# Down and cross output products in plain fp32 on 64 columns, with staging copies on ScalarE

**Profiler page.** One profiled execution on the slowest core, in us unless ns is written; L12 is line 12 of the kernel. 1 busy time (PEld: TensorE's weight loads), 2 busy tenths in 40 slices (PEclk: granted clock), 3 DMA queues, 4 the chain that ended last, 5 costly groups with the idle time before them and its releaser, 6 DMA issues.

```text
span 793.0 us, 9880 instructions; the slowest of 8 cores (786.2 to 793.0 us)
## 1 busy us (share of the span) xinstructions
PE 725.3 (91%) x3507; PEld 581.1 (73%) x3507; DVE 516.7 (65%) x974; ACT 426.0 (54%) x751; POOL 130.7 (16%) x85
## 2 busy tenths in 40 slices
PE   4999999979999899999997998979979998699994
PEld 3888787868646799878786844779858886577773
DVE  5995664593365526136459166569898867599997
ACT  4434464675253433346467354366687464478773
POOL 0876232002031055413200220000000000000000
PEclk9999999998999999999998899989989787678887
DMA  8842122122022053203344304766697998799990
GB/s 243 125 143 81 47 74 80 54 81 77 1 48 52 0 146 105 79 30 80 81 103 113 91 1 122 210 208 183 159 301 234 294 285 254 224 270 289 282 280 22
DMA packets 73490, 110.03 MB, mean 139 GB/s; under 512 B 7150, under 2 KB 37858, under 8 KB 73442
## 3 DMA queue, kind: packets, MB, share of 16 engines
q1 hardware_dynamic: 73442, 109.41, 49.9%
HBM read 109.13 MB, written 0.26 MB: 138 GB/s over the span
## 4 chain that ended last, share of the span: by engine, by line
PE 58%; DVE 22%; ACT 10%; issue 7%; DMA 0%; DVEq 0%; ACTq 0%
PE psum L625 37%; DVE w_lo L1472 7%; ACT w_hi L1064 5%; PE psum L865 2%; PE psum L589 2%; PE psum L867 2%; PE psum L759 2%; PE psum L654 2%; PE psum L819 2%; PE psum L656 2%; PE psum L655 2%; PE psum L818 2%; PE psum L765 1%; PE psum L839 1%; DVE stage L2007 1%
## 5 line engine op out<-in xcount | busy, mean ns | idle before, releaser
L2231 POOL TENSOR_TENSOR w_lo<-w_raw,w_hi 128x1024 fp32r<-128x1024 f32 (+3 forms) x43 | 99.6, 2337 | 276.6 <-ACT w_hi L1064 276.6
L625 PE MATMUL psum<-a_hl,w_hi 128*128 128x512 f32 (+2 forms) x480 | 140.7, 380 | 2.8 <-DVE a_hl L1530 2.8
L625 PE MATMUL psum<-w_hi,a_hl 128*128 128x512 f32 (+2 forms) x432 | 134.6, 393 | 2.4 <-DVE a_hl L1530 2.4
L625 PEld LDWEIGHTS psum<-w_hi,a_hl 128*128 128x128 f32 x432 | 94.5, 233 | 13.9 <-POOL w_lo L2231 1.8
L625 PEld LDWEIGHTS psum<-a_hl,w_hi 128*128 128x128 f32 x480 | 89.5, 195 | 18.8 <-DVE a_hl L1530 2.3
L625 PE MATMUL psum<-a_hl,w_lo 128*128 128x512 f32 (+2 forms) x240 | 90.8, 378 | 0.0
L625 PE MATMUL psum<-w_lo,a_hl 128*128 128x512 f32 (+2 forms) x216 | 84.6, 392 | 0.0
L1064 ACT ACTIVATE w_hi<-w_raw 128x1024 fp32r<-128x1024 f32 (+3 forms) x72 | 71.7, 1026 | 15.4 <-DMA w_raw<-in_w_in 9.8
L625 PEld LDWEIGHTS psum<-w_lo,a_hl 128*128 128x128 f32 x216 | 50.3, 233 | 5.1
L625 PEld LDWEIGHTS psum<-a_hl,w_lo 128*128 128x128 f32 x240 | 46.8, 195 | 7.6
L865 PE MATMUL psum<-w_hi,own_hl 128*128 128x512 f32 x96 | 45.3, 472 | 3.4 <-DVE own_hl L1528 1.9
(11 more groups left out here) (353 smaller groups left out, 1522.6 us busy)
## 6 DMA issues: line engine op xcount, KB each, us to landing
w_raw<-in_w_in SPq DMA_DIRECT2D x33, 512.0 KB, 4.9
w_raw<-in_w_out SPq DMA_DIRECT2D x14, 512.0 KB, 4.8
a_raw<-in_w_gate_up SPq DMA_DIRECT2D x26, 256.0 KB, 8.9
w_late<-in_w_gate_up SPq DMA_DIRECT2D x16, 256.0 KB, 8.2
w_late<-in_w_down SPq DMA_DIRECT2D x8, 512.0 KB, 11.9
w_more<-in_w_in SPq DMA_DIRECT2D x7, 512.0 KB, 7.6
w_ffn<-in_w_gate_up SPq DMA_DIRECT2D x14, 256.0 KB, 8.5
w_raw<-in_w_in SPq DMA_DIRECT2D x7, 448.0 KB, 4.7
```

The lines of the kernel that those rows point to most:

```text
L625: ins = nc.tensor.matmul(ps, lhs, rhs, start=(first and k == 0 and i == 0), stop=(final and k == total - 1 and i == 2))
L2231: g.tensor_tensor(w_lo[:, u % HRING, 0:kk * n_], raw_view(u), w_hi[:, u % HRING, 0:kk * n_].bitcast(F32), ALU.subtract).then_inc(sems["w_s ...
```

**Old kernel.**

| what | value |
|---|---|
| time, median of 3 runs | 793.88 us (793.27 to 794.57) |
| profiled execution, its own time | 795.06 us |
| its span, slowest core | 793.0 us |
| PE busy | 725.3 us (91%) |
| DVE busy | 516.7 us (65%) |
| ACT busy | 426.0 us (54%) |
| POOL busy | 130.7 us (16%) |
| DMA, mean over the span | 139 GB/s |

**Computes.**

```python
# cross attention: o is (512, 512)
o = jnp.einsum('bhsm,bmhd->bshd', p, v.astype(jnp.float32)).astype(c.dtype)
return o.reshape(B, S, MEM_W) @ w_o              # w_o_cross: 512 x 1024
...
f = rmsnorm_2(h, g_ffn[l])
gt, up = jnp.split(f @ w_gate_up[l], 2, axis=-1) # w_gate_up: 1024 x 5632
h = h + (jax.nn.silu(gt) * up) @ w_down[l]       # w_down: 2816 x 1024
...
return rmsnorm_2(h, g_final)
```

**Modification.** The products with `w_o_cross` (`oc`) and `w_down` (`dn`) go through a new `direct_product`: the raw fp32 weight is streamed against the plain fp32 rows, 64 stationary columns, with even k-tiles into partitions 0 to 63 of the sum and odd ones into 64 to 127. Their weight units are neither rounded nor split, take no place in the rings of six, and free their raw buffers when TensorE has used them. The rows (`yc`, `f_prod`) aren't split either; `f_prod` gets three buffers in place of `f_hl`'s two. The copies to `stage` in the feed-forward layer move from VectorE to ScalarE. Two semaphores are merged into one (`head_rs`).

```diff
+HALVES = (slice(0, OWN), OWN_ROWS)
+DIRECT = ('dn', 'oc')
...
+    direct = {u for key, ids in blocks.items() if key[0] in DIRECT for u, _ in ids}
+    split_units = [u for u in range(n_units) if u not in direct]
+    turn_of = {u: i for i, u in enumerate(split_units)}
+
+    def ring_row(u):
+        return turn_of[u] % HRING
+
+    def ring_before(u):
+
+        return split_units[turn_of[u] - HRING] if turn_of[u] >= HRING else None
...
-        free.append((slot, ("w_split", u), last_unit))
+        free.append((slot, ("w_used" if u in direct else "w_split", u), last_unit))
...
+        def direct_product(key, lhs, wait, ps=None, first=True, final=True):
+
+            if ps is None:
+                ps = take(key)
+            total = sum(kk for _, kk in blocks[key])
+            k = 0
+            for u, kk in blocks[key]:
+                pe.wait_ge(*done("w_raw", u))
+                raw = raw_view(u).rearrange("p (k n) -> p k n", k=kk)
+                pe.wait_ge(*done(*wait))
+                for j in range(kk):
+                    ins = nc.tensor.matmul(ps[HALVES[j % 2], :], lhs(k), raw[:, j, :], start=(first and k < 2),
+                                           stop=(final and k >= total - 2), skip_group_check=True)
+                    k += 1
+                done_units[0] += 1
+                if k < total:
+                    ins.then_inc(sems["w_used"], pe.mark("w_used"))
+                    c.marks[("w_used", u)] = c.marks[("w_used",)]
+            ins.then_inc(sems["psum_ready"], ready(key))
+            c.marks[("w_used", u)] = c.marks[("psum_ready",) + key]
...
         for b in range(2):
-            own_product(("oc", b), lambda k: yc_hl[:, k], wait=lambda k: ("yc_split",))
+            direct_product(("oc", b), lambda k: yc[:, k, :], ("yc",))
...
-                own_product(("dn", i, b), lambda k: f_hl[:, i % 2, k], wait=lambda k: ("f_split", i), ps=sums[b],
-                            first=(i == 0), final=(i == FFN - 1))
+                direct_product(("dn", i, b), lambda k: f_prod[:, i % 3, k, :], ("f_prod", i), ps=sums[b],
+                               first=(i == 0), final=(i == FFN - 1))
...
 # ScalarE
         ps = bank_of("cpv")
-        nc.scalar.activation(yc_hl[:, :, 0, :], own_tiles(ps), ACT.Copy).then_inc(sems["yc_hi"], act.mark("yc_hi"))
+        nc.scalar.activation(yc[:, :, :], own_tiles(ps), ACT.Copy).then_inc(sems["yc"], act.mark("yc", frees=("cpv",)))
         own_norm("ffn", (("oc", 1), HRING))
+
+        def put_on_stage(i, look):
+
+            ps = bank_of("gu", i, look=look)
+            before = staged[staged.index(("gu", i)) - STAGES]
+            act.wait_ge(sems["psum_ready"], at("psum_ready", "T", *before))
+            nc.scalar.activation(stage_of(("gu", i)), ps, ACT.Copy).then_inc(sems["staged_act"],
+                act.mark("staged_act", i, frees=("gu", i)))
+            c.marks[("staged", "gu", i)] = c.marks[("staged_act", i)]
+
+        put_on_stage(0, HRING - 1)
         for i in range(FFN):
             look = 2 if i >= FFN - 2 else HRING - 1
+            if i + 1 < FFN:
+                put_on_stage(i + 1, look)
             ps = bank_of("T", "gu", i, look=look)
             if i > 0:
                 act.wait_ge(sems["f_prod"], at("f_prod", i - 1))
             nc.scalar.activation(f_silu[:, :, :], own_tiles(ps, 2), ACT.Silu).then_inc(sems["f_silu"],
                 act.mark("f_silu", i, frees=("T", "gu", i)))
             round_past(("T", "gu", i), look + 1)
-            act.wait_ge(sems["f_prod"], at("f_prod", i))
-            if i >= 2:
-                act.wait_ge(sems["psum_ready"], at("psum_ready", "dn", i - 2, 1))
-            nc.scalar.activation(f_hl[:, i % 2, :, 0, :], f_prod[:, :, :], ACT.Copy).then_inc(sems["f_hi"],
-                act.mark("f_hi", i))
...
 # VectorE
-        ps = bank_of("cpv")
-        dve.wait_ge(sems["yc_hi"], at("yc_hi"))
-        split_lo(("yc_split",), yc_hl[:, :, 1, :], own_tiles(ps), yc_hl[:, :, 0, :], frees=("cpv",))
         own_norm(("oc",), "ffn")
-        put_on_stage(("gu", 0))
         for i in range(FFN):
             if i + 1 < FFN:
-                put_on_stage(("gu", i + 1), look=2 if i + 2 == FFN else None)
+                lo_past(("gu", i + 1), 2 if i + 2 == FFN else None)
             look = (2 if i == FFN - 2 else 1) if i >= FFN - 2 else LOOK_DVE_OWN
             ps = bank_of("T", "gu", i, look=look)
             dve.wait_ge(sems["f_silu"], at("f_silu", i))
-            if i > 0:
-                dve.wait_ge(sems["f_split"], at("f_split", i - 1))
-            v.tensor_tensor(f_prod[:, :, :], own_tiles(ps)[:, 2:4, :], f_silu[:, :, :],
+            if i >= 3:
+                dve.wait_ge(sems["psum_ready"], at("psum_ready", "dn", i - 3, 1))
+            v.tensor_tensor(f_prod[:, i % 3], own_tiles(ps)[:, 2:4, :], f_silu[:, :, :],
                 ALU.mult).then_inc(sems["f_prod"], dve.mark("f_prod", i, frees=("T", "gu", i)))
             lo_past(("T", "gu", i), look + 1)
-            dve.wait_ge(*dve.last)
-            dve.wait_ge(sems["f_hi"], at("f_hi", i))
-            split_lo(("f_split", i), f_hl[:, i % 2, :, 1, :], f_prod[:, :, :], f_hl[:, i % 2, :, 0, :])
```

More of the change, by code:

```diff
@@ L97 @@
     "act_exp", "act_sq", "alpha_exp", "alpha_in", "angles", "attn_bias", "c_copied", "c_hi", "c_norm",
-    "c_split", "const", "cumulated", "decay", "dve_step", "exps", "f_hi", "f_prod", "f_silu",
-    "f_split", "gains", "gate", "gate_in", "gla_intra", "gla_kend", "gla_kinv", "gla_state", "gla_y", "half_squares",
-    "k2_copied", "k_copied", "k_normed", "k_roped", "k_rs", "ke_copied", "km_copied", "ln_den",
+    "c_split", "const", "cumulated", "decay", "dve_step", "exps", "f_prod", "f_silu",
+    "gains", "gate", "gate_in", "gla_intra", "gla_kend", "gla_kinv", "gla_state", "gla_y", "half_squares", "head_rs",
+    "k2_copied", "k_copied", "k_normed", "k_roped", "ke_copied", "km_copied", "ln_den",
     "load_gains", "load_mem", "load_place_sg_b", "load_small",     "load_x0", "load_x1", "load_x2", "load_x3", "lr_copied", "m_hi", "m_split", "mem_n", "merged", "mg_hi",
@@ L105 @@
     "pc_exp", "pct", "pool_step", "probs", "probs_act", "probs_t", "probs_tv", "psum_ready", "pt2", "q2_copied",
-    "q_copied", "q_normed", "q_roped", "q_rs", "qc_copied", "qkT", "qk_copied", "result", "result_act", "sgu_y", "silu_g",
-    "silu_m", "sincos", "softplus", "staged", "stored", "sv_gelu", "sv_normed", "to_end", "u_gelu", "v2_copied",
+    "q_copied", "q_normed", "q_roped", "qc_copied", "qkT", "qk_copied", "result", "result_act", "sgu_y", "silu_g",
+    "silu_m", "sincos", "softplus", "staged", "staged_act", "stored", "sv_gelu", "sv_normed", "to_end", "u_gelu", "v2_copied",
     "v_copied", "vm_copied", "vmem_copied", "w_hi", "w_split", "w_split_dve", "w_used", "ws_masked",
     "wst_copied", "x", "x_half", "x_hi", "x_rs", "x_split", "x_squares", "xn", "xn_act", "y_hi", "y_split", "ya_hi",
-    "ya_split", "yc_hi", "yc_split", "ys_hi", "ys_split",
+    "ya_split", "yc", "ys_hi", "ys_split",
 ] + [f"w_raw{slot}" for slot in range(RRING + MORE_SLOTS + LATE_SLOTS + LAST_SLOTS + TEMP_SLOTS + OLD_SLOTS + FFN_SLOTS) if
@@ L279, in program @@
     pct = place("pct", [P, 4, P], kb(65))
-    yc_hl = place("yc_hl", [P, CH, 2, OWN], kb(67), F32R)
+    yc = place("yc", [P, CH, OWN], kb(67))
     m_hl = place("m_hl", [P, 2, DK, MEM], A_AT + kb(16), F32R)
@@ L300, in program @@
     f_silu = place("f_silu", [P, 2, OWN], X_AT + kb(8))
-    f_prod = place("f_prod", [P, 2, OWN], X_AT + kb(8.5))
-    f_hl = place("f_hl", [P, 2, 2, 2, OWN], X_AT + kb(9), F32R)
+    f_prod = place("f_prod", [P, 3, 2, OWN], X_AT + kb(8.5))
     w_more = place("w_more", [P, MORE_SLOTS, UNIT], kb(73))
@@ L441, in program @@
     n_units = len(units)
+    direct = {u for key, ids in blocks.items() if key[0] in DIRECT for u, _ in ids}
[5 more added lines that the diff above has]
+        return split_units[turn_of[u] - HRING] if turn_of[u] >= HRING else None
     def unit_view(ring, u, kk, n):
-        return ring[:, u % HRING, 0:kk * n].rearrange("p (k n) -> p k n", k=kk)
+        return ring[:, ring_row(u), 0:kk * n].rearrange("p (k n) -> p k n", k=kk)
     slots, slot_sem = [], []
@@ L881, in turn @@
             for part_, n in parts:
-                pe.wait_ge(sems["staged"], at("staged", *part_))
+                pe.wait_ge(*done("staged", *part_))
                 for f in range(n // P):
@@ L1059, in round_until @@
                 u = rounded[0]
+                rounded[0] += 1
+                if u in direct:
+                    continue
                 _, kk, n_, _ = units[u]
                 act.wait_ge(*done("w_raw", u))
-                if u >= HRING:
-                    act.wait_ge(*done("w_used", u - HRING))
-                nc.scalar.activation(w_hi[:, u % HRING, 0:kk * n_], raw_view(u),
+                if ring_before(u) is not None:
+                    act.wait_ge(*done("w_used", ring_before(u)))
```

(22 more changed lines are left out.)

**Estimate beforehand.** VectorE and TensorE were taken to bind the feed-forward round together, with DMA saturated, and TensorE alone after the change. Steady rounds 2, tail 3.5 and cross output 1.5 us sum to 7 us off: 787 us, range 779.5 to 794.

**Effect.** Change in run time: -1.1%.

The changed kernel takes 785.29 us (784.52 to 785.84, four runs) against 793.62 us (four runs of the kernel before): ratio 0.9893, interval 0.9875 to 0.9910, so 1.1% faster. Some executions on record here are some per cent longer, with cores of one die at a lower granted clock than the other's; ratios leave them out. The profiled execution took 784.52 us, its slowest core 782.7 us.

The account below looks back on a forecast made before the run.

Parts of the forecast that it names:

- VectorE and ScalarE fall to 5 to 5.5 us a round and TensorE alone binds: Feed-forward rounds: VectorE loses two of six weight splits (2.35 us) and the staging copy; ScalarE trades two roundings for it.
- TensorE's own work stays the same: Down products: plain fp32 on 64 columns again takes eight instructions of 0.26 us a round, judged from the score products.
- Two engines bind together, so the steady rounds give 0.1 to 0.5 us each, 2 us in all: Steady feed-forward rounds of 7.93 us: VectorE busy 7.90, TensorE 7.81, so only TensorE's gap can be gained, some 2 us.
- DMA was seen to be saturated, and feared only for buffers held longer: Feed-forward weight loads: down weights hold their buffers until TensorE has used them, which could delay later loads; no size given.
- The tail, 3.5 us: After the last down product: residuals no longer follow two splits, nothing waits for the last product's low part; about 3.5 us.
- The cross output, 1.5 us for its splits: Cross output: the split of its input and four weight splits go, about 1.5 us of them on the path.
- The sum: Whole kernel: steady rounds 2, tail 3.5 and cross output 1.5 us make 7 us of gain.
- The clock as the way to a slower end: Feed-forward stage: at a granted clock of 0.73 its 80 us become 89, ending near 796 us; slower given 0.14.
- The staging copies, counted with VectorE's relief: Feed-forward rounds: the staging copy leaves VectorE for ScalarE, counted together with two weight splits, 2.35 us the pair.

**Why the prediction was right, and which of its terms were off.**

The forecast was 787 us (779.5 to 794), faster; measured were 785.29 us against 793.62 us. The main cause of the gain is that VectorE set the feed-forward round, and that two of its six weight splits and the staging copy went away (the two splits alone are enough, as said below): at a granted clock of 1.00 the round fell from 7.93 us, of which VectorE was busy 7.9, to 6.64 us, of which TensorE is busy all. When three useless subtractions a round were put on VectorE in the changed kernel, it took 801.3 to 802.0 us, with rounds of 8.8 us at a granted clock of 1.00, in which TensorE had 1.9 us to spare; when only the staging copy was taken off VectorE in the kernel before, rounds fell by the copy's 0.6 us to 7.33 us and the time to 790.8 us.

*VectorE and ScalarE fall to 5 to 5.5 us a round and TensorE alone binds: right.* They measured 4.83 and 4.7 us, and TensorE was busy all of the round, 6.64 us at a granted clock of 1.00 and 7.69 at 0.81.

*TensorE's own work stays the same: right.* The forecast read, from small score products on alternating halves, that plain fp32 with 64 columns costs the same eight slots a round as the split form. The down product measured 1.86 us for its eight instructions at a granted clock of 1.00, 0.233 us each, as the split products at that clock. It rests on the halves: with all k-tiles on one half the eight take 3.65 us, rounds 8.36 us, and the fastest runs 797.3 us, slower than before the change (ratio 1.0039). The Trainium skill's page "TensorEngine Tiling (Array Packing)", Key Properties, says that different tiles can load weights and multiply in parallel; these two numbers agree.

*Two engines bind together, so the steady rounds give 0.1 to 0.5 us each, 2 us in all: wrong, and the largest miss.* TensorE's 7.81 busy us of a 7.93 us round were read on one core, at a granted clock of 0.81. In the same execution cores 2 to 5 were at 1.00, with TensorE busy 7.03 us, and their rounds were 7.93 us too. A round that doesn't move when another engine's clock moves isn't that engine's: VectorE alone held it. At 0.81 the forecast's figure holds: a round of the changed kernel at that clock takes 7.69 us, 0.24 less. At 1.00 it is 1.29 us less. With DMA out of the way (half of the down weights' bytes left out) the clock was 1.00 on all cores, the rounds were 6.64 us throughout, and the nine rounds from the first turn to the tenth took 57.75 us in place of 69.7: 12 us to be had, not 2.

*DMA was seen to be saturated, and feared only for buffers held longer: a term was left out.* A round needs six units of 0.524 MB; at 6.64 us that is 474 GB/s, at 7.93 us it was 397, and the full queues moved about 300 GB/s. The difference is drawn from the buffers that were filled ahead, and at the faster pace they run out around 740 us: late rounds of 7.9 to 12.8 us on cores 4 to 7, ScalarE idle 5.42 us for one weight unit, a transfer of 10.54 us on the chain. The stage of 72.1 us on average fell to 65.3 us with 5.8 MB less to load. So about 6.8 us of the 14 us which the change was worth in this stage were given back to DMA; on the four cores that ran at about 0.90 in the middle rounds part of it was the lower clock, which took up time in which the others waited. The Trainium skill's page "HBM Reference", Specifications (TRN2), gives about 358 GB/s to each core when both cores of a pair stream; with all eight cores at it, and DMA at 0.98 to 1.01, the changed kernel moved 292 to 306 between 735 and 758 us, so less than the page gives.

*The tail, 3.5 us: right in kind, too large.* The forecast was that the last residuals no longer stand behind two weight splits and the low part of the last product. From the last turn to the end of the last down product 6.7 us became 4.8 on average, and the rest of the span 10.05 became 9.56: 2.4 us.

*The cross output, 1.5 us for its splits: too large.* From the turn of the cross query to the first up product 23.1 us became 22.2 on average: 0.9 us.

*The sum.* In the stage 79.4 - 72.1 = 7.3 us (1.9 of them in its last products), behind it 0.5 us, at the cross output 0.9 us: 8.7 us, where the medians differ by 8.3 and the spans of the two profiled executions by 10.3 (2.2 of these lie ahead of the changed part). The forecast of 7 us came near by luck: a rounds term 10 us too small met a DMA term of nearly 7 us that was missing, and the two smaller terms were 1.7 us too large. Both mistakes have one root: each engine was judged by its busy share in one window on one core, and the supply of bytes was not set against the new pace.

*The clock as the way to a slower end: not borne out.* The fear was that a TensorE without pauses would be granted less, 0.73 as in one stretch before. It was busy 20.00 of 20 us at a granted clock of 1.00 on core 7, and with half of the down weights' bytes left out 60.00 of 60 us at 1.00 (702 to 762 us, core 4). On the four cores where the clock did fall, to 0.81 in single rounds, it cost 1.05 us in each of these, but the stage was no longer than on the others (69.6 to 72.2 us against 71.3 to 74.4), because the others waited for DMA instead. What made the clock fall there no run shows.

*The staging copies, counted with VectorE's relief.* Moved alone they were worth a ratio of 0.9952; put back on VectorE in the changed kernel they cost nothing that shows (rounds of 6.64 us, VectorE 5.5 us of them). The two parts of the change don't add: both take load off the same engine, and the direct products alone take off enough.

What stays open: the work ahead of the cross query, which the change doesn't touch, ended 2.2 us earlier in the profiled execution after the change (665.4 against 667.6 us, mean of the cores). With only the staging copies moved it ended at 666.5 us, so about 1 us of it can come without the direct products. The granted clock differed too (0.72 between 640 and 700 us on four cores before, 0.86 to 0.89 on all cores after). No run separates these; the account above leaves it out.

**What to carry to other kernels.**

Look at the same round on all cores: where their clocks differ, a round of equal length on all of them tells at once which engine does not set it. Before a bound engine is relieved, work out the next limits at the new pace, bytes a round over microseconds a round against what full queues have delivered, because filled buffers hide a shortage until near the end. When each core has only 64 rows, plain fp32 on alternating partition halves cost TensorE the same here as a high and low split (eight instructions 0.233 us apart in either form), and saves the engines that make the split; all of it hangs on the alternation.

**What the runs showed of the hardware.**

- A plain fp32 product with 64 stationary columns and 512 moving ones is two instructions; on alternating halves they start 0.233 us apart at a granted clock of 1.00, on one half a group of eight takes 3.65 us, 0.45 us each.
- A round that TensorE filled took 6.64 us at a granted clock of 1.00 and 7.69 us at 0.81 in the same execution of the changed kernel (cores 7 and 3): 1.16 times as long.
- In the execution before, cores 0 and 1 were granted 0.81 through the feed-forward stage, and cores 2 and 3 of the same die 1.00, all with rounds of 7.93 us. The Trainium skill's page "TensorE: Matmul & The Clock Gate", Part 1, names a state of 13/16 of the clock for a whole die; the figure agrees with 0.81, the whole die doesn't.
